# A mixture-of-experts encoder kernel: 64- and 96-row items go through one half of the down weights for all their units and then through the other half

## The diff under test

In a 64-row item the second and third down steps change places, and the signal `s_d03` comes after the second of four steps instead of the third. In a 96-row item `down_rest` is cut in two halves; unit 2's transposes stand one step earlier; all three units go through half 0 of the weights, then `s_d03` is given, then all three go through half 1. The 32- and 128-row paths stay. The number of matmuls stays.

```diff
-                def down_rest():
+                def down_rest(half):
                     pe.wait_ge(s_aTm, UNIT * j + 2 + 2)
                     at = 4 * HALF + 2 * BLK
-                    for c in range(4):
+                    for c in (2 * half, 2 * half + 1):
                         for s in range(2):
                             k = 2 * c + s
                             for h in range(4):
                                 mm = pe.matmul(PS[32 * h:32 * h + 32, at:at + BLK],
                                                actT[:, 4 + s, 32 * c:32 * c + 32],
                                                wdn[:, k, h * BLK:(h + 1) * BLK], start=False, stop=(k == DT - 1))
-                        if c == 1:
-                            mm.then_inc(s_d03, 1)
                     return mm
...
                     down_bias()
                     down_64(0, 0)
                     hidden(1)
+                    down_64(1, 0).then_inc(s_d03, 1)
                     down_64(0, 1)
-                    down_64(1, 0).then_inc(s_d03, 1)
                     down_64(1, 1).then_inc(s_dps, 1)
                 if tokens == 96:
...
                     rows(1)
                     down_bias()
                     down_64(0, 0)
-                    down_64(0, 1)
                     hidden(2)
                     down_64(1, 0)
+                    down_rest(0).then_inc(s_d03, 1)
+                    down_64(0, 1)
                     down_64(1, 1)
-                    down_rest().then_inc(s_dps, 1)
+                    down_rest(1).then_inc(s_dps, 1)
```

## What the kernel has to compute

```python
def expert_block(args):
    e, tok, gt = args
    xb = hf[tok]
    g = xb @ w_gate[e] + b_gate[e]
    u = xb @ w_up[e] + b_up[e]
    g = jnp.minimum(g, SWIGLU_LIMIT)
    u = jnp.clip(u, -SWIGLU_LIMIT, SWIGLU_LIMIT)
    act = (u + 1.0) * (g * jax.nn.sigmoid(g * SWIGLU_ALPHA))
    y = act @ w_down[e] + b_down[e]
    return y * gt[:, None].astype(y.dtype)
```

## Baseline

| what | value |
|---|---|
| median of 3 runs | 2254.27 us (2251.91 to 2256.68) |
| profiled execution | 2253.07 us |
| its span in the trace | 2251.1 us |
| TensorE busy | 2180.8 us, 97% of the span |
| granted TensorE clock, mean share of full | 0.985 |
| VectorE, ScalarE, GpSimd busy | 29%, 25%, 20% |
| weight loads of SyncE (queue q1) | 443.80 MB, 51.1% of 16 DMA engines' span |

### Profiler output for the unedited kernel

The page is one execution under the profiler, slowest core; times in us unless marked ns, Lnnn a source line. Parts: engine busy times, 40 slices in busy tenths (PEclk is TensorE's granted clock), DMA queues, the critical chain, the costliest instruction groups (busy, mean ns, idle before and its releaser), DMA issues.

```text
span 2251.1 us, 30785 instructions
## 1 busy us (share of the span) xinstructions
PE 2180.8 (97%) x10323; PEld 1008.7 (45%) x10324; DVE 652.4 (29%) x1919; ACT 563.4 (25%) x1156; POOL 457.7 (20%) x490
## 2 busy tenths in 40 slices
PE   8999899996999999999999899999999999999997
PEld 4444477543444344344434434434443444444443
DVE  2100599354312223121123213312112221222233
ACT  2000488311221222211122212222112221222223
POOL 1014011213121212211121221221122112122222
PEclk9999999997999999999999999999999999999998
DMA  7100300234567967948869795793889967677775
GB/s 267 40 0 0 150 1 1 71 140 168 180 208 289 370 226 243 326 148 325 304 230 340 239 371 186 241 366 107 326 318 370 360 219 284 252 252 261 253 262 187
DMA packets 148184, 499.68 MB, mean 222 GB/s; under 512 B 10137, under 2 KB 34350, under 8 KB 146574
## 3 DMA queue, kind: packets, MB, share of 16 engines
q1 hardware_dynamic: 112480, 443.80, 51.1%
q0 software_dynamic: 33792, 50.35, 10.9%
q10 hardware_dynamic: 1874, 5.02, 0.6%
HBM read 460.84 MB, written 42.50 MB: 224 GB/s over the span
## 4 chain that ended last, share of the span: by engine, by line
PE 94%; DMA 3%; DVE 1%; issue 1%; ACT 0%; POOL 0%; SPq 0%; ACTq 0%; DVEq 0%; POOLq 0%
PE psum L1510 41%; PE psum L1546 14%; PE psum L1255 10%; PE psum L1310 5%; PE psum L1557 4%; PE psum L1299 3%; PE psum L1328 3%; PE psum L1423 2%; PE psum L1492 2%; DMA weights<-in_w_down 2%; PE psum L1518 2%; PE psum L1504 2%; PE psum L1569 1%; PE psum L1581 1%; PE psum L1337 1%; DMA weights<-in_w_up 1%
## 5 line engine op out<-in xcount | busy, mean ns | idle before, releaser
L1510 PE MATMUL psum<-weights,work 128*128 128x512 f32 (+2 forms) x3008 | 968.6, 594 | 0.0
L1510 PEld LDWEIGHTS psum<-weights,work 128*128 128x128 f32 (+2 forms) x3008 | 365.1, 159 | 449.9 <-issue 443.9
L606 POOL DMA_INDIRECT residual_rows<-work x184 | 287.1, 1560 | 446.0 <-ACT work L806 399.6
L1546 PE MATMUL psum<-weights,work 128*128 128x512 f32 x768 | 337.5, 592 | 0.0
L1064 DVE TENSOR_REDUCE work<-psum 128x8 f32 x47 | 8.6, 184 | 792.6 <-PE psum L1437 792.6
L565 POOL DMA_INDIRECT work<-normed_rows,work x48 | 49.3, 1028 | 862.6 <-DVE work L1051 801.7
L1255 PE MATMUL psum<-weights 128*128 128x512 f32 x512 | 220.9, 593 | 1.3 <-DVE weights L878 1.3
L1546 PEld LDWEIGHTS psum<-weights,work 128*128 128x128 f32 x768 | 143.9, 190 | 164.4 <-issue 160.8
L778 ACT ACTIVATE work<-psum 128x256 f32<-128x256 f32 x188 | 71.9, 382 | 384.4 <-PE psum L1510 362.1
L765 ACT ACTIVATE work<-psum 128x512 f32<-128x512 f32 x96 | 57.6, 600 | 436.3 <-PE psum L1423 436.3
L1143 DVE TENSOR_SCALAR work<-psum 128x256 f32<-128x256 f32 x188 | 79.6, 423 | 261.1 <-ACT work L778 254.4
(11 more groups left out here) (214 smaller groups left out, 1656.3 us busy)
## 6 DMA issues: line engine op xcount, KB each, us to landing
weights<-in_w_gate SPq DMA_DIRECT2D x64, 2048.0 KB, 7.9
weights<-in_w_up SPq DMA_DIRECT2D x64, 2048.0 KB, 13.6
weights<-in_w_down SPq DMA_DIRECT2D x64, 2048.0 KB, 11.4
weights<-in_w_in SPq DMA_DIRECT2D x8, 1024.0 KB, 15.8
residual_rows<-x SPq DMA_DIRECT2D x9, 512.0 KB, 5.1
normed_rows<-work ACTq DMA_DIRECT2D x9, 512.0 KB, 4.8
x<-in_x SPq DMA_DIRECT2D x8, 512.0 KB, 9.4
bias_rows_repeated<-bias_rows SPq DMA_DIRECT2D x4, 1024.0 KB, 9.9
```

Of the source, the lines that this page charges most:

```text
L606: pl.indirect_dma_start(acc_d[:, :], bass.IndirectOffsetOnAxis(dest[:, b:b + 1], 0), yrow[:, b * BLK:(b + 1) * BLK], None, compute_op=ALU. ...
L1510: mm = pe.matmul(out.rearrange("p (m n) -> p m n", m=2), xT[:, k, lo:lo + cols], wgu[:, :, k, blk * BLK:(blk + 1) * BLK], start=False, sto ...
L1546: mm = pe.matmul(bank(4 + h), actT[:, k, :], wdn[:, k, h * HALF:(h + 1) * HALF], start=False, stop=(k == DT - 1))
```

## Forecast, written ahead of the run

TensorE, with 94% of the chain of waits, was taken to bound the kernel. 5 x 0.54 + 6 x 0.29 = 4.4 us took the profiled 2253.07 to 2257.5, as a median 2258.7; range 2253.5 to 2262.5.

## Timing with the edit

The edit hardly moved the run time (+0.28%).

The changed kernel took 2260.65 us, the median of 13 runs (2257.82 to 2261.70). The kernel before, run beside it, took 2252.89 (13 runs, 2250.40 to 2257.51). The ratio is 1.0028, with a 95% interval of 1.0021 to 1.0035. That is 0.0028 x 2252.89 = 6.3 us slower (4.7 to 7.9), and the whole interval lies over the 0.2% of the forecast's bound. The two medians alone lie 7.8 us apart; I go by the ratio and its interval. The profiled execution of the changed kernel took 2261.44 us with a span of 2259.3, against 2253.07 and 2251.1 before: 8.2 us more of span.

A forecast was written before the change was run, and what follows sets the result against it.

The forecast's parts named there:

- The new wait in 64-row items: Step behind the transposes waits for ScalarE's copy: 0.54 us idle in each of 7 items, 3.8 us.
- upper bound of 0.71: Most the new wait per 64-row item could cost: 0.54 plus 0.17 if matmul overlap is lost once more.
- The switches of shape: Two more switches between 64- and 32-column runs per 96-row item: 0.29 us each item, 2.3 us over eight.
- full drain: Dearer case at the 96-row switches: each costs 0.07 us more, 0.43 us per item, 3.4 us instead of 2.3.
- The transposes moved ahead, no new wait: 96-row items: unit 2's transposes start 1.2 us after their input; its copy is done with 1.3 us to spare.
- The early load is worth nothing: Down load issued 3.58 us (96-row) or 1.25 us (64-row) earlier into a full queue: gain 0.
- What the waits swallow: Delays just ahead of three weight waits vanish: 2 of 7 64-row and 2 of 8 96-row items cost nothing.
- clock's share: Half-clock stretch of 1.7 us may come or go at each of the two long waits; neither sign likelier.
- The sum: Whole kernel: 5 x 0.54 + 6 x 0.29 = 4.4 us slower, 0.20% of the time.
- slower rival: Nothing swallowed at the three waits, switches drain: all 15 items pay, 6.1 or 7.2 us, about 2261; chance 0.22.
- faster rival: Earlier load shortens the three weight waits by 5.9 us, half-clock episodes go: -3.2 us, 2251; chance 0.08.
- hidden one: ScalarE's copy overlaps or TensorE's queue takes up the gaps; only the switches remain: 1.7 us, 2256; chance 0.15.

The follow-up runs named there:

- e6_cover: Changed kernel with half a step of unit 0 put behind the transposes in 64-row items; 2256.96 us, ratio 1.0017 to the kernel before.
- e3_late_signal: Changed kernel with `s_d03` given one or two steps later, so the next down load is issued nearly when it was before; 2261.46 us, ratio 1.0036.
- relieved pair: Kernel before and changed kernel, both with the load of the first half of down cut to a quarter; 2246.61 and 2251.93 us.

## Afterwards

### Why the prediction was right or wrong

**The new wait in 64-row items: right.** 0.54 us each from start to start, seven times (0.47 of it stands as idle time in the trace), released by ScalarE's L782. The earlier trace rows gave it from the copy's end and the release time. Taking it away in `e6_cover` gave back what was counted. The upper bound of 0.71 was worked out wrongly: it sets the 0.597 us of one record against the 0.43 between pairs, where records follow each other every 3.44 / 16 = 0.215 us. Nothing came to hang on it.

**The switches of shape: right.** 0.29 us per 96-row item in the chain, +0.24 to +0.29 over the eight items' lengths. The price of a run between switches, 0.14 or 0.15 us whatever its length, held for the switch from 32 to 64 columns, which the trace before did not show. TensorE's timeline at two of the switches of item 5:

```profile
773.76 1.93 PE L1569 MATMUL psum<-weights,work 128*32 128x256 f32 x32
775.63 3.65 PE L1557 MATMUL psum<-weights,work 128*64 128x512 f32 x16
779.21 1.93 PE L1569 MATMUL psum<-weights,work 128*32 128x256 f32 x32
```

The 32-column run ends at 775.69 and the 64-column one starts at 775.63; that ends at 779.28 and the next starts at 779.21. So each starts 0.06 to 0.07 us before the modelled end of the one ahead of it, in both directions. The Trainium skill, "TensorEngine Tiling (Array Packing)", section Key Properties, speaks of a drain at a change of mode. What the trace shows at such a change is the 0.14 or 0.15 us per run. The 0.43 us per item that I had worked out for a full drain did not come: 0.29 did. The chain has five pieces, 1.87, 1.87, 1.86, 3.58 and 1.86 us; my list of what would be seen named only four of them.

**The transposes moved ahead, no new wait: right.** L1569 has no idle time before it in the groups after.

**The early load is worth nothing: right to some tenths of a microsecond.** SyncE issued it 3.43 us earlier in item 5 and the landing did not come earlier. Without the early issue (`e3_late_signal`) it came 0.3 us later still than in the latest of the four traces of the changed kernel, so a small gain is not excluded. In the relieved pair, where the queue has room, the last byte did land 1.2 us earlier (45.6 against 46.8), and no wait was there to profit.

**What the waits swallow: wrong at one of three places, and this is the step that failed.** At the second and the third wait what was lost ahead vanished: +0.08 and -0.03 us in sum, and the moments at which these waits end did not move. At the first, I took the landing as fixed by the full queue and expected a wait shorter by 0.29 us. The landing moved back by 1.0 us (means of 50.7 and 51.7 us over four traces each), so the wait grew from a mean of 2.95 to 3.68 us instead: 1.0 us later, less the 0.26 that item 5 itself is late. That is 0.7 of the 2.06 us. The clock then added the larger part, the other 1.3: the stretch at 1.2 GHz behind the wait was 0 to 3.4 us long before and 3.4 to 6.8 after, on average 3.4 us more. I had let the clock's share come or go with neither sign likelier. It had a sign here: the wait ahead of it had become longer. What moved the landing is argued above, with the code fetch, and not shown.

**The sum.** 4.4 us was forecast. The same terms measured 2.70 + 1.68 = 4.4 us. The mis-sized term is the one put at minus 0.29 us, in items 6 and 7: it is +2.1 over four traces each. With the 0.26 us of item 5 that thus is not swallowed, 4.4 + 0.3 + 2.1 = 6.8, and the timed runs say 6.3 (4.7 to 7.9). Most of the 0.5 us of the 32-row items in the table comes from the first trace of before (69.80 us, the other three 70.82 to 71.03).

**The median, the range and the rivals.** 2260.65 us lies 2 us over the forecast of 2258.7 and inside 2253.5 to 2262.5. It is inside because the range was wide enough for all items paying and for the clock, not because the later landing was foreseen. The forecast stood just under the 0.2% bound and the result stands over it; I had given "same" 0.49 and "slower" 0.44, and it is slower. The slower rival named 2261, nearly the time measured, but by other means: it let every item pay and, in the dearer of its two sums, every switch cost 0.07 us more. Two of the three places did swallow, and no switch cost more than the 0.14 or 0.15. (The rival's figure of 0.31 us per pair, from which on it would decide, holds for my own sum, 2.7 + 6 x 0.30 = 4.5; with all items paying, 0.09 would do.) The faster rival is excluded by the ratio and by the waits for weights, which are still 11.6 us where it would have left 5.9, and the hidden one by the seven waits.

### What to carry to other kernels

- When two steps change places, look at the copy that stands between a producer and its consumer on another engine. The step that went away was the cover; its absence costs copy end plus release minus the old start, and here the trace gave that to a hundredth of a microsecond.
- "A delay ahead of a wait for data is swallowed" holds only while the landing stands still. Check the landing itself in more than one trace. If it moves, the wait grows with it, and the TensorE clock behind a longer wait can cost as much again: here 0.7 us of wait came with 1.3 us of slower clock.
- Take a second trace of the unchanged kernel before explaining the last microsecond or two. Here 1.2 us of the difference between two traces, and 1.6 us in one pair of items, were there without any change.

### What the runs showed of the hardware

- **Code fetches share the DMA engines with the weights.** 16 KB packets of the instruction queue took 0.88 to 1.6 us each. Of the 24 in the kernel, 17 came ahead of the items and the other seven in items 0, 1, 2 and 5, the first ones of their sizes. Two were in the first 96-row item. The second of these came within 0.1 us of the same place in every trace of the kernel before and within 0.4 us in every trace of the changed ones, 4 us apart between the two; 128 instructions more ahead of the loop did not move it. While it was on its way among the weight packets, these filled 15.4 engines' time instead of 16.4.
- **The clock behind a wait of 2.4 to 4.7 us.** After an idle time of 2.4 us TensorE had 3.4 us at 1.2 GHz, after 2.8 and 3.1 us none, after 3.3 to 3.8 us 3.4 or 6.8, and after 4.2 us and more 6.8. The length of the idle time alone does not decide it, but longer waits were mostly followed by longer stretches. In 10 us that begin 0.3 to 0.6 us ahead of the wait's end the granted clock was 0.83 before and 0.70 after.

This stretch in the kernel before, and then in the kernel after (us, busy by engine, clock, DMA share, GB/s):

```profile
794.00:804.00 10.00, 9.42 (x47) 4.62 (x48) 2.20 (x6) 2.85 (x5) 4.27 (x4) 0.83 0.29 66
```

```profile
797.00:807.00 10.00, 9.71 (x45) 4.39 (x46) 2.20 (x6) 2.85 (x5) 4.14 (x3) 0.70 0.29 66
```

- **The release from ScalarE to TensorE** cost 0.05 us wherever it was looked at: 540.84 - 540.79 in the old wait, and 0.052 to 0.054 us in each of the seven new ones.
